# Moving one input transfer and its norm later in an eight-core encoder layer, and joining two output transfers

**Trace summary.** How to read it: one execution, slowest core, us unless ns; L and a number is a source line. 1 busy time by engine, 2 the same in 40 slices (tenths; PEclk the granted TensorE clock), 3 DMA queues, 4 the chain that set the end, 5 groups by cost and what they waited for, 6 DMA issues and landing times.

```text
span 264.1 us, 5234 instructions; the slowest of 8 cores (261.6 to 264.1 us)
## 1 busy us (share of the span) xinstructions
PE 257.4 (97%) x2104; PEld 249.8 (95%) x2104; DVE 159.6 (60%) x414; ACT 81.4 (31%) x143; POOL 6.6 (2%) x22
## 2 busy tenths in 40 slices
PE   8799899999999999999999999999999999999995
PEld 8699899999999999999999999999999999999994
DVE  0552682855954462322223278988888898898783
ACT  1365322542611712111111373234133323403400
POOL 0000000000300000000002200000000000000000
PEclk9999999999999999999999999999999999999999
DMA  6999999999999999789999999999999999992002
GB/s 141 304 312 318 351 329 334 270 266 337 333 336 334 315 281 301 239 258 255 334 331 324 347 327 305 303 330 331 340 312 333 330 342 306 331 319 110 0 2 79
DMA packets 18663, 74.97 MB, mean 284 GB/s; under 512 B 1488, under 2 KB 2000, under 8 KB 18640
## 3 DMA queue, kind: packets, MB, share of 16 engines
q1 hardware_dynamic: 18560, 74.58, 88.2%
q10 hardware_dynamic: 80, 0.07, 0.1%
HBM read 74.11 MB, written 0.52 MB: 283 GB/s over the span
## 4 chain that ended last, share of the span: by engine, by line
PE 87%; DMA 7%; SPq 4%; issue 0%; DVE 0%
PE psum L840 67%; PE psum L1012 12%; DMA ring<-in_w_a 7%; PE psum L904 5%; SPq L366 3%; PE psum L887 1%; SPq L374 1%; PE psum L919 0%; PE psum L955 0%; PE psum L967 0%; PE psum L933 0%; PE psum L1001 0%; PE psum L852 0%; SPq L373 0%; PE psum L917 0%
## 5 line engine op out<-in xcount | busy, mean ns | idle before, releaser
L840 PEld LDWEIGHTS psum<-scratch,ring 128*128 128x128 f32 x704 | 81.7, 190 | 1.6
L840 PE MATMUL psum<-scratch,ring 128*128 128x130 f32 x704 | 82.0, 274 | 0.0
L840 PE MATMUL psum<-h,ring 128*128 128x130 f32 (+1 forms) x640 | 76.4, 276 | 0.8 <-DMA ring<-in_w_a 0.8
L840 PEld LDWEIGHTS psum<-h,ring 128*128 128x128 f32 x640 | 73.8, 191 | 1.2 <-DMA ring<-in_w_a 1.0
L439 ACT ACTIVATE scratch<-psum,const_sb 128x130 f32<-128x130 f32 (+1 forms) x25 | 9.4, 375 | 51.9 <-PE psum L840 51.9
L568 DVE TENSOR_TENSOR split_lo<-ring,split_hi 128x2048 fp32r<-128x2048 f32 x11 | 25.1, 2283 | 0.0
L542 ACT ACTIVATE parts_hi<-scratch 128x128 fp32r<-128x128 f32 x22 | 6.8, 311 | 51.4 <-DVE scratch L813 51.4
L754 DVE TENSOR_TENSOR scratch<-psum,scratch 128x130 f32<-128x130 f32 x16 | 4.7, 292 | 29.5 <-PE psum L840 29.1
L433 ACT ACTIVATE split_hi<-ring 128x2048 fp32r<-128x2048 f32 x11 | 20.9, 1898 | 0.0
L1012 PE MATMUL psum<-split_hi,parts_hi 128*128 128x512 f32 (+1 forms) x46 | 19.3, 421 | 0.0
L1012 PE MATMUL psum<-split_lo,parts_hi 128*128 128x512 f32 (+1 forms) x46 | 17.8, 387 | 0.0
(11 more groups left out here) (142 smaller groups left out, 287.7 us busy)
## 6 DMA issues: line engine op xcount, KB each, us to landing
ring<-in_w_up SPq DMA_DIRECT2D x22, 1024.0 KB, 11.4
ring<-in_w_down SPq DMA_DIRECT2D x11, 1024.0 KB, 12.2
ring<-in_w_ga SPq DMA_DIRECT2D x8, 768.0 KB, 21.4
ring<-in_w_gc SPq DMA_DIRECT2D x8, 768.0 KB, 8.6
ring<-in_w_gb SPq DMA_DIRECT2D x8, 768.0 KB, 5.6
ring<-in_w_a SPq DMA_DIRECT2D x5, 1024.0 KB, 21.5
ring<-in_w_out SPq DMA_DIRECT2D x4, 1024.0 KB, 8.4
ring<-in_w_kq SPq DMA_DIRECT2D x5, 512.0 KB, 11.0
```

Source lines behind the costliest of these rows:

```text
L840: mm = pe.matmul(bank(z % 4, width), ring[:, n % RING, at + k * P:at + (k + 1) * P], moving[:, k, first:first + width], start=k == 0, stop ...
```

**Timings so far.**

- time, median of 3: 265.7 us (265.06 to 266.12)
- time of the profiled execution: 265.88 us
- its span, slowest core (core 5); all cores: 264.1 us; 261.6 to 264.1 us
- granted TensorE clock: 0.999 to 1.0 of full on every core
- PE, DVE, ACT busy: 257.4 (97%), 159.6 (60%), 81.4 (31%) us
- data moved from 20 to 25, 25 to 30, 30 to 35 us: 317, 337, 339 GB/s (DMA share 0.98, 1.01, 0.99)
- `x_prev` transfer (L374) on core 5: issued from 9.07 us, 17.3 us to landing
- waits of TensorE for w_a on cores 0, 2, 4, 6: 1.0, 0.9, 0.3, 0.5 us

**Reference program.**

```python
def hybrid_layer(x, ...):
    h = rmsnorm(x, mix_norm_g)
    z = h @ w_in + b_in
    a_b, a_c, a_h, q, k, v, s_u, s_v, gate = jnp.split(z, SPLIT_POINTS, axis=-1)
    y_a = a_b * causal_dwconv(a_c * a_h, conv_a_w)
    y_b = sliding_window_attention(q, k, v, q_norm_g, k_norm_g, attn_sink)
    y_c = spatial_gating(jax.nn.gelu(s_u), jax.nn.gelu(s_v), sgu_norm_g, sgu_w, sgu_b)
    ...
    merged = jnp.sum(gates * proj, axis=2)
    x = x + merged @ w_out
    hf = rmsnorm(x, ffn_norm_g)
    up = causal_dwconv(hf @ w_up, conv_f_w)
    g, val = jnp.split(up, 2, axis=-1)
    return x + (jax.nn.silu(g) * val) @ w_down
```

**Modification.** The load of `x_prev` is issued after the third megabyte of w_a. The square of it comes after ScalarE's read of the first c tile, the additions come after VectorE's branch_a(0), the sum matmul comes after the second group of branch A, and VectorE's reciprocal and scaling come after branch_a(1). The last quarter of the output, which went as two halves of 64 partitions from SyncE and ScalarE, goes as one transfer from SyncE.

```diff
-            sp.dma_start(xp[:, :, :], x_prev).then_inc(xp_in, 16)
             for n in range(BY_BLOCKS, len(STREAM)):
                 load(n)
+                if STREAM[n] == ("a", 2):
+                    sp.dma_start(xp[:, :, :], x_prev).then_inc(xp_in, 16)
...
-            for n, cols in enumerate((slice(0, 512), slice(512, 768))):
+            for n, cols in enumerate((slice(0, 512), slice(512, 768), slice(768, D))):
                 sp.wait_ge(out_ready, n + 1)
                 sp.dma_start(out[:, cols], x1_rows[:, cols]).then_inc(out_done, 16)
-            sp.wait_ge(out_ready, 3)
-            sp.dma_start(out[0:P // 2, 768:D], x1_rows[0:P // 2, 768:D]).then_inc(out_done, 16)
-            sp.wait_ge(out_done, 64)
+            sp.wait_ge(out_done, 48)
...
+
+            def read_c(j):
+                read(Z_A + 3 * j, a_c[:, j, :], ACT.Identity, BIAS_OF[Z_A] + 3 * j, WA)
+
+            read_c(0)
             act.wait_ge(xp_in, 16)
             act.activation(xp_sq, xp[:, :, :], ACT.Square).then_inc(x_squared, 1)
-
-            def read_c(j):
-                read(Z_A + 3 * j, a_c[:, j, :], ACT.Identity, BIAS_OF[Z_A] + 3 * j, WA)
-
-            read_c(0)
+            read_c(1)
             act.wait_ge(x_summed, 2)
             act.activation(rms_x[:, 0:TP], bank(5, TP), ACT.Sqrt, bias=eps[:, :], scale=1.0 / D).then_inc(x_rooted, 1)
-            read_c(1)
             act.wait_ge(hp_ready, KD)
             act.activation(h_hi[:, :, 0:TP], h[:, :, 0:TP], ACT.Copy).then_inc(h_split, 1)
             read_c(2)
...
-
-            act.wait_ge(out_ready, 3)
-            act.dma_start(out[P // 2:P, 768:D], x1_rows[P // 2:P, 768:D]).then_inc(out_done, 16)
...
+            branch_a(0)
             dve.wait_ge(x_squared, 5)
             for k in range(1, KD):
                 if k > 1:
                     dve.wait_ge(x_added, KD + k - 2)
                 dve.tensor_tensor(xp_sq[:, 0, :], xp_sq[:, 0, :], xp_sq[:, k, :], ALU.add).then_inc(x_added, 1)
-            branch_a(0)
+            branch_a(1)
             dve.wait_ge(x_rooted, 2)
             dve.reciprocal(rs_x[:, 0:TP], rms_x[:, 0:TP]).then_inc(x_scale, 1)
             dve.wait_ge(x_scale, 2)
             for k in range(KD):
                 dve.scalar_tensor_tensor(out=h[:, k, 0:TP], in0=xp[:, k, :], scalar=col(C_MIX + k), in1=rs_x[:, 0:TP],
                                          op0=ALU.mult, op1=ALU.mult).then_inc(hp_ready, 1)
-            branch_a(1)
             dve.wait_ge(hp_ready, KD)
             split_h(slice(0, TP), 2)
             branch_a(2)
...
-                if j == 0:
+                if j == 1:
                     pe.wait_ge(x_rooted, 1)
                     pe.wait_ge(x_added, 2 * (KD - 1))
                     sums(bank(5, TP), ones[:, :], xp_sq[:, 0, :]).then_inc(x_summed, 1)
```

More of the change, by code:

```diff
@@ L465, in _ @@
                            bias=eps[:, :], scale=1.0 / HD).then_inc(q_rooted, 1)
-            act.wait_ge(xp_in, 16)
-            act.activation(xp_sq, xp[:, :, :], ACT.Square).then_inc(x_squared, 1)
             def read_c(j):
@@ L472, in _ @@
             read_c(0)
+            act.wait_ge(xp_in, 16)
+            act.activation(xp_sq, xp[:, :, :], ACT.Square).then_inc(x_squared, 1)
+            read_c(1)
             act.wait_ge(x_summed, 2)
             act.activation(rms_x[:, 0:TP], bank(5, TP), ACT.Sqrt, bias=eps[:, :], scale=1.0 / D).then_inc(x_rooted, 1)
-            read_c(1)
             act.wait_ge(hp_ready, KD)
```

**Forecast.** TensorE, busy 97% of the span, was taken as the bound, so only its idle time and tail could shrink. 0.85 us less and 0.1 us more took 265.7 to 265.0 us, range 264.3 to 266.0.

**Outcome.** The kernel needs nearly the same time, 0.4% less.

The changed kernel took 264.75 us (median; 264.22 to 264.87) against 265.7 us, a ratio of 0.996 with a 95% interval of 0.9948 to 0.9973: 0.95 us less, in the range of the forecast. Times are compared between executions at full granted clock only, and of the last two experiments, which ran at 0.82 to 0.88, only the stretch after the last matmul is read, where TensorE has no part.

The account below looks back on a forecast made before the run.

Parts of the forecast that it names:

- TensorE's wait for w_a would go: Before the third branch-A product: with x_prev moved behind, w_a's megabyte lands near 28.4, removing 0.85 us idle.
- Its size: Gain from the removed TensorE wait in branch A: 0.85 us, smaller on cores where it was 0.3 to 0.5 us.
- the later norm would cost nothing: At the norm matmul after branch A's six products: sum ready at about 36.4, products end at about 36.7.
- the split of h and of the weights would be in time for the key product: Before the key product: last split needed at about 47.4, ready at about 47.0; nothing becomes visible.
- one transfer at the end would cost 0.1 us more than two halves: Last output quarter: same bytes in one transfer, estimated 0.1 us more for issue and landing.
- The way to the other side: x_prev lands 1.5 us later; TensorE waits for the sum and split of h: 266.6 us; slower by over 0.5%: 0.09.

Follow-up runs that it names:

- the last two experiments: Kernel before with the last quarter as two 128-column transfers: 2.75 us from last addition to end; with both 64-partition halves issued by SyncE: 3.50 us.

**Why the prediction was right, and where its sum was not.**

The time was forecast at 265.0 us (264.3 to 266.0) and came out at 264.75 us, against 265.7 before. The main cause of the faster kernel is twofold, and the runs show both halves. TensorE no longer waits for the second megabyte of w_a, because the 496 KB of preceding tokens no longer lie ahead of it in the queue: the stretch from the first branch-A matmul to the last addition became 0.52 us shorter on the mean of the cores. And the last output quarter is no longer cut into two transfers of 64 partitions: the stretch from the start of the last addition to the end became 0.43 us shorter. The forecast had a gain of 0.85 us for the first and a loss of 0.1 us for the second. One was too much by 0.33 us, the other too little by 0.53 us, and that they largely cancelled is luck. The mechanism was right for the first half only.

- **That TensorE's wait for w_a would go: right.** The forecast took a 0.85 us idle time before the third branch-A product, on the slowest core, as removed. After the change the wait is 0 on all eight cores. With the last transfer as after the change and the order of the norm kept late but the load put back ahead of w_a, it was back on seven of eight cores (0.56 us on the mean), and the stretch from the first branch-A matmul to the last addition was 235.30 us, against 235.28 before and 234.76 after. So the place in the queue is the cause. With everything but the change of the last transfer, two cores still waited, 0.2 and 0.3 us, so the wait can still occur, but rarely.
- **Its size: too large.** 0.85 us is one core's wait. On the mean of the cores it was 0.57 us before the change, and 0.26, 0.40 and 0.56 us in three other kernels with the tokens still ahead of w_a. The forecast said that the gain is smaller on cores with a shorter wait, but put 0.85 into the sum.
- **That the later norm would cost nothing: right for five cores, not for three.** The forecast had the additions done about 0.3 us before TensorE's six products (36.4 against 36.7). Measured on core 5 they were done 0.15 us before the norm matmul began. On cores 4, 6 and 7, where the preceding tokens landed 7.9 to 8.2 us after the first branch-A matmul, and not 6.9 to 7.4 as on the others, TensorE waited 0.6, 0.4 and 0.4 us for them. That gives back 0.17 us on the mean. The step took one core's margin of 0.3 us for a margin of all, where the landing varies by over 1 us between cores.
- **That the split of h and of the weights would be in time for the key product: right.** Forecast 0.4 us ahead, measured 0.56 us ahead on core 5 (45.85 against 46.41), and TensorE waited for it on no core.
- **That one transfer at the end would cost 0.1 us more than two halves: wrong.** This is the step that failed outright. It went by the bytes, which are the same, and by two issues side by side. Measured, the stretch from the start of the last addition to the end fell from 3.16 to 2.73 us. With this part of the change alone it was 2.79 us; with everything but this part 3.21 us. With the whole quarter issued by ScalarE it was 2.81 us, so the queue is not the cause; with two transfers on two queues cut by columns, 128 partitions each, it was 2.75 us, so the number of transfers is not; with both halves of 64 partitions from SyncE one after the other it was 3.50 us, and the first alone took its 0.55 us to issue. A transfer over 64 partitions took 0.55 us or more to issue, one over 128 partitions 0.33 us on SyncE and 0.37 us on ScalarE, with the same number of bytes or twice as many. That is 0.2 us of the 0.43. The rest lies behind the issue: from the start of its issue to landing a half of 64 partitions took 0.4 us longer than a cut by columns of the same bytes, on either queue, so about 0.2 us more than the issue explains. Why it also lands later is not shown.
- **The way to the other side, 266.6 us by a landing of the preceding tokens 1.5 us later than estimated:** the first of its two waits was seen in small, the 0.4 to 0.6 us on three cores. The second, for the split of h, did not come.

The Trainium skill, DMA: Bandwidth & Descriptors, section "Rules for kernel authors", says of two transfers to disjoint partition halves "Don't bother", since both use the same 16 DMA engines, and advises one 128-partition transfer. The traces agree with the advice: the stretch from the last addition to the end is 2.67 to 2.81 us with one transfer and 3.16 to 3.50 us with halves. Two transfers at once are not what costs here, though, as two cut by columns took 2.75 us.

How firm the sizes are: the whole change has a ratio of 0.996 (0.9948 to 0.9973). Each part timed alone, beside the kernel before, came to 0.9989 (0.9973 to 1.0005) for the last transfer and 0.9991 (0.9973 to 1.0008) for the earlier part, neither of which is resolved by itself; the attribution rests on the stretches in the traces. Averaged over the eight cores' spans, where the noise is less, the parts give 0.31 and 0.32 us of 262.41 us. The 0.52 and 0.43 us are from one trace of each kernel, and the trace of the kernel before was a long one: its spans average 262.81 us, and 26 later executions of the same kernel lay between 262.19 and 262.70. The seven executions of the whole change average 261.89 us, 0.52 us below the 262.41, close to the 0.63 us of the parts. So the two parts are best taken as 0.3 to 0.5 us each. The whole change was not timed beside its parts, and the kernel before had a median of 265.7 us in one measurement and 265.18 us in the next, so the 0.95 us itself stays open by a few tenths.

**What to carry to other kernels.**

When one saturated queue feeds TensorE, look for a transfer that lies ahead of the wanted one and is wanted later. Move it back with all the work that hangs on it, and check the landing on every core: here it varied by 1.3 us between the cores, and the slack read off one core was not that of the others. The mean wait over the cores, 0.57 us, was the better estimate of the gain than the 0.85 us of the slowest core. And for the last output, try one transfer over 128 partitions, or a cut by columns, before a cut into halves of 64 partitions: the bytes were the same, and the halves cost 0.4 us. Other cuts across partitions were not tried.

**What was unexpected of the hardware.**

- The time to issue a store depends on how the partitions are cut. 128 partitions by 256 columns took 0.33 us on SyncE and 0.37 us on ScalarE, and so did 128 partitions by 128 columns; 64 partitions by 256 columns took 0.55 us on SyncE and 0.55 to 0.57 us on ScalarE, and in a row on SyncE 0.55 and then 0.57 to 0.59 us. On SyncE half the partitions took two thirds longer to issue. Why is not shown.
- Two engines issuing at once did not slow each other: cut by columns, they took 0.33 and 0.37 us, as long as either took alone for the whole quarter.
- Where the transfer of a quarter was cut by columns, it landed 1.70 us (SyncE) and 1.91 us (ScalarE) after the start of its issue, and as halves of 64 partitions 2.09 and 2.31 us, with the same bytes in each.
